# A residual stream kept channel-major instead of token-major, with every chunk's square summed by its own product in the output stages

## The chip, the cores and the metric

One Trainium2 chip, the kernel on all 8 of its cores, each on its own share of the batch: one prompt (16 meta tokens and 2048 prompt tokens) and 16 sample sequences of 4 tokens, T = 2128 tokens a core. No core waits for another. The metric is the device time of the slowest core, in microseconds (us); lower is better.

## The reference, cut to what matters

```python
D_MODEL = 1024; C_CONV = C_POOL = 512; D_FF = 2816; CONV_WIDTH = 31; EPS = 1e-6

def rmsnorm(x, g):
    xf = x.astype(jnp.float32)
    y = xf * lax.rsqrt(jnp.mean(xf * xf, axis=-1, keepdims=True) + EPS)
    ...
# per layer (DEPTH = 1)
x += 0.5 * SwiGLU_1(RMSNorm(x))
x += W_out [ ConvGroup(h) ; PoolGroup(h) ] + b_out,   h = RMSNorm(x),  z = h W_in + b_in
x += 0.5 * SwiGLU_2(RMSNorm(x))
# and the trunk ends with one final RMSNorm
```

ConvGroup is a gate, a causal depthwise convolution of width 31, a LayerNorm over channels and a swish; PoolGroup takes trailing means and a small linear map. Both run channel-major in both kernels and are not touched here beyond the places at which their steps stand between others. So there are four norms over the 1024 channels of each token: n1 and d1 and out (each ahead of a large product) and d2, the final one.

## The kernel before

The tokens are worked in two groups, G = 0 with 1024 and G = 1 with 1104 tokens. Activations that feed a product are channel-major: `xa` and `xb` hold 8 chunks of 128 channels by the group's tokens in bf16, and `h` holds the 22 chunks of the SwiGLU's hidden width. Gate and up products (`gate_up`, L502 and L507) run on tiles of tokens, 2 of 512 in group 0 and 3 of 368 in group 1. A unit is 8 gate products and 8 up products of one tile with one weight slot.

The residual x is token-major: blocks of 128 tokens by 1024 channels in f32, 17 blocks (the last has 80 tokens), in six staging buffers `stg`. Between stages it lives in DRAM as `xr`. A block goes through these steps:

- PE: `down` (L540; 2 halves of 512 channels by 22 products) or `out` (L582; 2 halves by 8 products). The tokens of `h` are the stationary operand and the weights stream by, so a product is 512 columns wide.
- DVE: `residual` (L974) adds each half from PSUM to the block.
- ACT: stores the block to `xr` (L460), takes the sum of its squares with `accum_out` (L738), and Ln and Exp of one column (L740, L742): the block's 1/rms is 128 numbers.
- DVE: `normalise` (L964) multiplies by that and by the gain, which lies as a 128x1024 table `gb1` or `gb2`.
- PE: `transpose` (L594), 8 products of 128 columns; ACT: `evacuate` (L771) copies them to `xa` or `xb`.

The order on each engine is written out by hand. PE runs gate/up of the first SwiGLU on group 0 ("gu(0,0)"), down(0,0), gu(0,1) with the input products z(0), down(0,1), z(1) with what PE does of the convolution, out(0), gu(1,0), down(1,0), out(1), gu(1,1), down(1,1): the first index is the SwiGLU, the second the group. LayerNorm of the convolution's output runs beside down(0,1) for group 0 and beside down(1,0) for group 1: copies and squares on ACT (L795, L796), products with a constant matrix (`ln_stats`), roots (L809, L811), and a swish (`ln_out`, L820), for which ACT loads another function table. Every transpose stands some products behind the step that feeds it: in out(0) and out(1) two blocks behind.

SP loads blocks of x. ACT's own queue stores them. POOL's queue loads the weights into a ring of 11 slots and adds b_out to `xr` in DRAM by 17 accumulating transfers (`add_bias`). During down(1,0) POOL stops sending weights, and goes on when the last block but one of out(1) is done:

```python
cast_until(("wd", 1, 0, 2))
e.wait_ge(pe_d.s, pe_d.at(("o", BLOCKS[1][-2], 1)))
cast_load(len(WEIGHTS))
```

## Time and profile before

| | |
|---|---|
| median of 3 runs | 1175.55 us (1175.27 to 1364.58) |
| profiled execution: its own time | 1175.59 us |
| profiled execution: span of its slowest core | 1174.0 us |
| PE busy | 1151.2 us (98%), 6356 products |
| DVE busy | 658.3 us (56%) |
| ACT busy | 409.2 us (35%) |
| POOL busy | 98.0 us (8%) |
| DMA, mean of the span | 133 GB/s |

Busy shares are of the span. The profiled execution is 1.59 us longer than its span, and within 0.1 us of the median, so times taken from it stand for the runs.

### The profile page before, as it was taken

The page shows a single profiled execution, that of the slowest core. Times are in us where ns is not written, and L with a number is a line of the kernel's source. Part 1 is how long each engine was busy: PE and PEld are TensorE (multiplying, and loading weights), DVE is VectorE, ACT ScalarE, POOL GpSimd, SP SyncE. Part 2 cuts the span into 40 slices and gives each one's busy share as a digit, 9 for nine tenths or more (in the row PEclk, how much of TensorE's full clock was granted, in tenths as well). Part 3 has the DMA queues.
Part 4 walks back from the last instruction along what each step waited for, and adds up shares of the span by engine and source line. Part 5 has one row for each costly group of instructions (what it writes and reads, how often), then busy time and mean ns, then how long its engine had stood idle before and what let it go on. Part 6 is the DMA issues. An engine that isn't in the chain of part 4 may idle for free.

```text
span 1174.0 us, 18745 instructions; the slowest of 8 cores (1170.1 to 1174.0 us)
## 1 busy us (share of the span) xinstructions
PE 1151.2 (98%) x6356; PEld 606.1 (52%) x6356; DVE 658.3 (56%) x769; ACT 409.2 (35%) x747; POOL 98.0 (8%) x176
## 2 busy tenths in 40 slices
PE   5999999999999999999999999999999999999997
PEld 4444444445566666444655444444444666666443
DVE  3133223542999999835377889999466322222222
ACT  6268511224313211243665313211476411111212
POOL 1100000010111110000100111111000100000000
PEclk8999999999999999999999999999999999999999
DMA  8999943259856564323996998666348994444231
GB/s 204 192 214 200 212 84 76 108 125 202 140 108 109 108 106 71 84 105 96 197 158 200 219 138 126 108 119 124 114 113 284 214 159 73 72 73 69 78 90 51
DMA packets 44474, 156.26 MB, mean 133 GB/s; under 512 B 5760, under 2 KB 6912, under 8 KB 44352
## 3 DMA queue, kind: packets, MB, share of 16 engines
q0 software_dynamic: 24848, 89.63, 46.6%
q1 hardware_dynamic: 13200, 43.55, 12.2%
q10 hardware_dynamic: 6336, 21.87, 4.8%
q8 instruction: 57, 0.93, 0.3%
q14 instruction: 33, 0.27, 0.1%
HBM read 209.50 MB, written 36.37 MB: 209 GB/s over the span
## 4 chain that ended last, share of the span: by engine, by line
PE 96%; DMA 2%; ACT 1%; issue 1%; SPq 0%; DVE 0%; ACTq 0%; DVEq 0%; POOLq 0%
PE psg L502 30%; PE psu L507 30%; PE psd L540 28%; PE psd L582 5%; PE pst L594 2%; DMA sb_stg<-xp 1%; DMA sb_w<-wgu 1%; ACT sb_xa L820 0%; PE psd L602 0%; PE psu L614 0%; PE psg L613 0%; PE psd L559 0%; ACT sb_xa L771 0%; DVE sb_stg L974 0%; SPq L1350 0%
## 5 line engine op out<-in xcount | busy, mean ns | idle before, releaser
L540 PE MATMUL psd<-sb_w,sb_h 128*128 128x512 bf16 (+1 forms) x1496 | 326.1, 379 | 0.0
L957 DVE TENSOR_TENSOR sb_h<-psu,sb_sg 128x368 bf16<-128x368 f32 (+1 forms) x220 | 131.7, 599 | 244.1 <-PE psu L507 226.6
L703 ACT ACTIVATE sb_sg<-psg 128x368 f32<-128x368 f32 (+1 forms) x220 | 115.6, 525 | 412.0 <-PE psg L502 389.1
L540 PEld LDWEIGHTS psd<-sb_w,sb_h 128*128 128x128 bf16 (+1 forms) x1496 | 147.6, 99 | 171.7
L502 PE MATMUL psg<-sb_xb,sb_w 128*128 128x368 bf16 x1200 | 211.5, 319 | 0.3 <-ACT sb_sg L712 0.3
L507 PE MATMUL psu<-sb_xb,sb_w 128*128 128x368 bf16 x1200 | 211.5, 319 | 0.0
L502 PE MATMUL psg<-sb_xa,sb_w 128*128 128x512 bf16 x800 | 190.3, 381 | 5.4 <-ACT sb_xa L771 3.0
L507 PE MATMUL psu<-sb_xa,sb_w 128*128 128x512 bf16 x800 | 189.4, 380 | 0.0
L738 ACT ACTIVATE sb_xn<-sb_stg 128x1024 bf16<-128x1024 f32 (+1 forms) x67 | 70.7, 1055 | 237.9 <-DVE sb_stg L974 231.6
L507 PEld LDWEIGHTS psu<-sb_xb,sb_w 128*128 128x128 bf16 x1200 | 117.4, 98 | 69.6
L502 PEld LDWEIGHTS psg<-sb_xb,sb_w 128*128 128x128 bf16 x1200 | 117.1, 98 | 70.3 <-issue 0.7
L974 DVE SCALAR_TENSOR_TENSOR sb_stg<-psd,sb_stg 128x512 f32<-128x512 f32 (+1 forms) x102 | 70.2, 690 | 139.5 <-PE psd L540 119.9
L1008 DVE SCALAR_TENSOR_TENSOR sb_xa<-sb_u,sb_consts,sb_xa 128x1024 f32<-128x1024 bf16 x104 | 129.1, 1277 | 0.0
L502 PEld LDWEIGHTS psg<-sb_xa,sb_w 128*128 128x128 bf16 x800 | 77.8, 98 | 96.4 <-issue 7.0
L507 PEld LDWEIGHTS psu<-sb_xa,sb_w 128*128 128x128 bf16 x800 | 78.5, 98 | 95.0 <-issue 1.1
L1008 DVE SCALAR_TENSOR_TENSOR sb_xb<-sb_u,sb_consts,sb_xb 128x1040 f32<-128x1040 bf16 x96 | 119.8, 1294 | 0.0
L1289 POOL DMA_DIRECT2D sb_w<-wgu x88 | 47.0, 541 | 600.4 <-PE psu L507 364.4
L964 DVE SCALAR_TENSOR_TENSOR sb_xn<-sb_stg,sb_rs,sb_gb 128x1024 bf16<-128x1024 f32 (+1 forms) x51 | 65.3, 1282 | 54.9 <-ACT sb_rs L742 52.1
L1289 POOL DMA_DIRECT2D sb_w<-wd x44 | 23.5, 534 | 289.8 <-PE psu L507 282.3
L1207 DVE SCALAR_TENSOR_TENSOR sb_stg<-sb_stg,sb_rs,sb_gb 128x1024 f32<-128x1024 f32 x16 | 20.5, 1284 | 29.3 <-ACT sb_rs L742 29.3
L594 PE MATMUL pst<-sb_ident,sb_xn 128*128 128x128 bf16 (+1 forms) x392 | 30.1, 221 | 6.6 <-DVE sb_xn L964 6.4
L594 PEld LDWEIGHTS pst<-sb_ident,sb_xn 128*128 128x128 bf16 (+1 forms) x392 | 26.0, 100 | 17.0 <-issue 7.3
(117 smaller groups left out, 565.1 us busy)
## 6 DMA issues: line engine op xcount, KB each, us to landing
sb_w<-wgu POOLq DMA_DIRECT2D x88, 512.0 KB, 14.9
sb_w<-wd POOLq DMA_DIRECT2D x44, 512.0 KB, 5.2
xr<-sb_stg ACTq DMA_DIRECT2D x32, 512.0 KB, 4.4
sb_stg<-xr SPq DMA_DIRECT2D x32, 512.0 KB, 5.3
sb_stg<-xp SPq DMA_DIRECT2D x30, 512.0 KB, 10.2
xr<-bout POOLq DMA_DIRECT2D x16, 512.0 KB, 8.8
sb_w<-win POOLq DMA_DIRECT2D x12, 512.0 KB, 16.9
yp<-sb_stg SPq DMA_DIRECT2D x8, 512.0 KB, 2.6
```

The source lines that it names most:

```text
L502: ins = e.matmul(psg[pair][:, 0:N], lhsT=gu_w(n, 0, kc), rhs=xT[G][:, kc, c0:c0 + N], start=(kc == 0), stop=(kc == KC - 1))
L507: ins = e.matmul(psu[pair][:, 0:N], lhsT=gu_w(n, 1, kc), rhs=xT[G][:, kc, c0:c0 + N], start=(kc == 0), stop=(kc == KC - 1))
L540: ins = e.matmul(psd[DNO[x] % 2][0:rows, :], lhsT=h[:, j, c0:c0 + rows], rhs=flat_w(n0, flat), start=(j == 0), stop=(j == JC - 1))
L582: ins = e.matmul(psd[DNO[x] % 2][0:rows, :], lhsT=lhs, rhs=w, start=(k == 0), stop=(k == KC - 1))
L594: ins = e.transpose(out=pst_of(v)[:, kc, 0:rows], in_=xn_t[n % NXN][0:rows, kc * 128:(kc + 1) * 128], identity=ident[0:rows, 0:rows])
L703: e.activation(out=dst[:, 0:N], in_=psg[UNIT_NO[u] % 2][:, 0:N], func=AF.Silu).then_inc(a_g.s, 1)
L738: e.activation(out=junk[0:rows, :], in_=stage(v)[0:rows, :], func=AF.Square, accum_out=ss[0:rows, n:n + 1]).then_inc(a_ss.s, 1)
L957: e.tensor_tensor(out=h[:, j, c0:c0 + N], in0=psu[UNIT_NO[u] % 2][:, 0:N], in1=sg_t[k][:, 0:N], op=ALU.mult).then_inc(v_un.s, 1)
L964: e.scalar_tensor_tensor(out=xn_t[XNO[v] % NXN][0:rows, :], in0=stage(v)[0:rows, :], scalar=rs[0:rows, n:n + 1], in1=gain[0:rows, :], op0= ...
L974: e.scalar_tensor_tensor(out=part, in0=psd[DNO[x] % 2][0:rows, :], scalar=scale, in1=part, op0=ALU.mult, op1=ALU.add).then_inc(v_x.s, 1)
L1008: ins = e.scalar_tensor_tensor(out=acc, in0=ubuf[:, c, k:k + Np], scalar=cc(C_WDW + c * CONV_W + k), in1=was, op0=ALU.mult, op1=ALU.add)
L1289: e.dma_start(out=ring[n % NW][:, :], in_=w_src(n), max_dma_last_dim=8192).then_inc(d_w[n % NW].s, 16)
```

## The change

The residual is now channel-major like everything else: x comes in as 8 chunks of 128 channels by T tokens, `xr` and y have the same shape, and a piece of work is one chunk of one tile ("a chunk": 128 channels by 512 or 368 tokens; 448, 448 and 208 in the last stage). Fifteen chunk buffers `xc` take the place of `stg`.

- `down` and `out` have the weights as the stationary operand and the tokens as the moving one. A chunk is 22 or 8 products of the tile's width.
- A norm's sum over channels is now a sum over partitions. ACT squares each chunk (`square`), DVE adds some of the squares together (`add_square`), and PE multiplies by a constant 128x128 matrix (`norm_stats`), which leaves the sum in every row of a PSUM bank `pss`. `sums_of` says which chunks go into one product. In the stages out(0) and out(1), and for the first tile of all, every chunk has a product of its own and DVE adds nothing.
- The squares that go into a product are written into four buffers `acc`, in turn; a square waits until the product that read its buffer last is done.
- `root` takes Ln and Exp of a whole tile, 128x512 or 128x368. `normalise` runs once for each chunk, with the gain as a column.
- Transposes, evacuations, the gain tables and the accumulating transfers of b_out are gone; b_out is a column in `residual`.
- POOL no longer waits for the end of out(1).

```diff
+LAST_TILES = ((0, 448), (448, 448), (896, 208))
...
+NX = 15
+NACC = 4
+NSQ = 3
...
+def sums_of(kind, G, t):
+
+    if kind == "out" or (kind, G, t) == ("n1", 0, 0):
+        return tuple((d,) for d in range(KC))
+    if kind == "n1" and G == 1:
+        return ((0, 1, 2, 3), (4, 5, 6, 7))
+    if kind == "d1" or (kind, G) == ("d2", 1):
+        return ((0, 1, 2, 3), (4, 5, 6), (7,))
+    return ((0, 1), (2, 3), (4, 5, 6), (7,))
+
...
+            def norm_stats(v, g0=0, g1=KC):
+
+                n = cols((*v, 0))[1]
+                bank = pss[VNO[v] % 2]
+                if VNO[v] >= 2 and g0 == 0:
+                    e.wait_ge(a_lg.s, a_lg.at(VISITS[VNO[v] - 2]))
+                sums = sums_of(*v)
+                for g in range(g0, min(g1, len(sums))):
+                    ch = (*v, sums[g][-1])
+                    if begins_sum(ch):
+                        e.wait_ge(a_sq.s, a_sq.at(ch))
+                    else:
+                        e.wait_ge(v_add.s, v_add.at(ch))
+                    e.matmul(bank[:, 0:n], lhsT=ones_ln[:, :], rhs=acc_of(ch)[:, 0:n], start=(g == 0), stop=(g == len(sums) - 1)).then_inc(pe_s.s, 1)
 
...
-            def down(f, b, half):
...
-                    ins = e.matmul(psd[DNO[x] % 2][0:rows, :], lhsT=h[:, j, c0:c0 + rows], rhs=flat_w(n0, flat), start=(j == 0), stop=(j == JC - 1))
...
+                    ins = e.matmul(psd[DNO[x] % 2][:, 0:N], lhsT=flat_w(n0, flat), rhs=h[:, j, c0:c0 + N], start=(j == 0), stop=(j == JC - 1))
...
             def down_phase(f, G):
                 g = ln_group(f, G)
-                done = []
-                for b, half in halves(G):
-                    down(f, b, half)
-                    if half == 0:
-                        continue
-                    done.append(b)
-                    if f == 0 and len(done) >= 2 and b < BLOCKS[G][-1]:
-                        transpose(("d1", done[-2]))
-                    t = len(done) - 1 - LN_AT[g] if g is not None else -1
-                    if g is not None and 0 <= t < len(TILES[g]):
-                        ln_stats(g, t)
+                for n, (_, _, t, d) in enumerate(chunks(f"d{f + 1}", G)):
+                    down(f, G, t, d)
+                    if t and d == 0:
+                        norm_stats((f"d{f + 1}", G, t - 1))
+                    if g is not None and n in LN_AT[g]:
+                        ln_stats(g, LN_AT[g][n])
+
+            def out_phase(G):
+                for _, _, t, d in chunks("out", G):
+                    out(G, t, d)
+                    if t and d == 1:
+                        norm_stats(("out", G, t - 1))
...
+            for g in range(KC):
+                norm_stats(("n1", 0, 0), g, g + 1)
+                warm(3)
...
+                if (j, t) == (1, 0):
+                    norm_stats(("n1", 0, 1))
+                if t == 1 and j in (9, 13, 17):
+                    norm_stats(("n1", 1, (j - 9) // 4))
...
+            def square(ch):
+
+                if ch[0] == "n1":
+                    e.wait_ge(*x_landed(ch))
                 else:
-                    e.wait_ge(v_x.s, v_x.at((v, 1)))
-                    if v[0] != "d2":
-                        store(e, v)
-                junk = xn_t[XNO[v] % NXN] if v in XNO else xn_t[n % NXN]
-                if v in XNO and XNO[v] >= NXN:
-                    e.wait_ge(pe_t.s, pe_t.at(NORMED[XNO[v] - NXN]))
-                e.activation(out=junk[0:rows, :], in_=stage(v)[0:rows, :], func=AF.Square, accum_out=ss[0:rows, n:n + 1]).then_inc(a_ss.s, 1)
-                e.wait_ge(a_ss.s, a_ss.at(v))
-                e.activation(out=sd[0:rows, n:n + 1], in_=ss[0:rows, n:n + 1], func=AF.Ln, scale=1.0 / D, bias=epsc[0:rows, 0:1]).then_inc(a_lg.s, 1)
+                    e.wait_ge(v_x.s, v_x.at(ch))
+                if begins_sum(ch):
+                    n = SNO[ch[:3], sum_of(ch)]
+                    if n >= NACC:
+                        e.wait_ge(pe_s.s, pe_s.at(SUMS[n - NACC]))
+                elif ANO[ch] >= NSQ:
+                    e.wait_ge(v_add.s, v_add.at(ADDED[ANO[ch] - NSQ]))
+                e.activation(out=square_of(ch), in_=xs(ch), func=AF.Square).then_inc(a_sq.s, 1)
+                if ch[0] in ("d1", "out"):
+                    store(e, ch)
...
+            def out_phase(G):
+                for ch in chunks("out", G):
+                    _, _, t, d = ch
+                    square(ch)
+                    if t and d == 1:
+                        root(("out", G, t - 1))
+                    if G == 1 and t == 0:
+                        if d == 0:
+                            root(("d2", 0, 1))
+                            ln_out(1, 2)
+                        if 2 <= d < 6:
+                            for i in (2 * d - 4, 2 * d - 3):
...
+            def normalise(ch):
+                kind, G, t, d = ch
+                c0, N = cols(ch)
+                gain = {"n1": C_G1, "d1": C_GM, "out": C_G2, "d2": C_GF}[kind]
+                if d == 0:
+                    e.wait_ge(a_rs.s, a_rs.at(ch[:3]))
+                    if kind == "out":
+                        e.wait_ge(a_c.s, a_c.at((G, len(TILES[G]) - 1, 3)))
...
+                    e.scalar_tensor_tensor(out=xs(ch), in0=psd[DNO[x] % 2][:, 0:N], scalar=cc(C_BO + ch[3]), in1=xs(ch), op0=ALU.add, op1=ALU.add).then_inc(v_x.s, 1)
...
+                e.tensor_tensor(out=x, in0=x, in1=square_of(ch), op=ALU.add).then_inc(v_add.s, 1)
...
+                    if t and 2 <= d < 6:
+                        normalise(("out", G, t - 1, 2 * d - 4))
+                        normalise(("out", G, t - 1, 2 * d - 3))
...
+                    if G == 1 and t == 0:
+                        if d == 0:
+                            ln_shift(1, 2)
+                        if 1 <= d < 5:
+                            normalise(("d2", 0, 1, 2 * d - 2))
+                            normalise(("d2", 0, 1, 2 * d - 1))
...
-            cast_until(("wd", 1, 0, 2))
-            e.wait_ge(pe_d.s, pe_d.at(("o", BLOCKS[1][-2], 1)))
             cast_load(len(WEIGHTS))
...
+                if n >= NX:
+                    was = CHUNKS[n - NX]
+                    e.wait_ge(v_xn.s, v_xn.at(was))
+                    if stored(was):
+                        e.wait_ge(*store_landed(was))
```

Three places show what stands in each engine's queue. In the names, `sb_xb` in `out` is the LayerNorm's output for group 1 and `sb_q` the pooled half; a number behind a name is the buffer.

PE in out(1), before: two blocks, each followed by the transposes of the block two ahead of it.

```order
L582 MATMUL psd0<-sb_xa,sb_xb 128x512 x4
L582 MATMUL psd0<-sb_xa,sb_q 128x512 x4
L582 MATMUL psd1<-sb_xa,sb_xb 128x512 x4
L582 MATMUL psd1<-sb_xa,sb_q 128x512 x4
L594 MATMUL pst0<-sb_ident,sb_xn0 128x128 x8
L582 MATMUL psd0<-sb_xa,sb_xb 128x512 x4
L582 MATMUL psd0<-sb_xa,sb_q 128x512 x4
L582 MATMUL psd1<-sb_xa,sb_xb 128x512 x4
L582 MATMUL psd1<-sb_xa,sb_q 128x512 x4
L594 MATMUL pst1<-sb_ident,sb_xn1 128x128 x8
```

PE in out(1), now: the last chunk of the first tile, the first two of the second, and then the sums of the first tile's 8 chunks.

```order
L565 MATMUL psd0<-sb_xb,sb_xa 128x368 x4
L565 MATMUL psd0<-sb_q,sb_xa 128x368 x4
L565 MATMUL psd1<-sb_xb,sb_xa 128x368 x4
L565 MATMUL psd1<-sb_q,sb_xa 128x368 x4
L498 MATMUL pss0<-sb_acc1,sb_ones_ln 128x368
L498 MATMUL pss0<-sb_acc2,sb_ones_ln 128x368
L498 MATMUL pss0<-sb_acc3,sb_ones_ln 128x368
L498 MATMUL pss0<-sb_acc0,sb_ones_ln 128x368
L498 MATMUL pss0<-sb_acc1,sb_ones_ln 128x368
L498 MATMUL pss0<-sb_acc2,sb_ones_ln 128x368
L498 MATMUL pss0<-sb_acc3,sb_ones_ln 128x368
L498 MATMUL pss0<-sb_acc0,sb_ones_ln 128x368
```

The sums take the place of the transposes, all of a tile at once, and the four `acc` buffers go round twice within them.

ACT in out(1), before: the store of a block, its square, Ln, Exp, and the evacuation of the block before the last.

```order
L460 DMA xr<-sb_stg4 128x1024 [waits v_x]
L738 ACTIVATE sb_xn2,sb_ss<-sb_stg4 128x1024 [waits pe_t]
L740 ACTIVATE sb_sd<-sb_ss,sb_epsc 128x1 [waits a_ss]
L742 ACTIVATE sb_rs<-sb_sd 128x1 [waits a_lg]
L771 ACTIVATE sb_xb<-pst0 128x8x128 [waits pe_t]
```

ACT in out(1), now, over the first chunks of the first tile, with y the output of the last tile of down(1,0) (`L429` stores to `xr`, `L437` to y).

```order
L697 ACTIVATE sb_acc3<-sb_xc9 128x368 [waits v_x,pe_s]
L429 DMA xr<-sb_xc9 128x368
L437 DMA y<-sb_xc14 128x512 [waits v_xn]
L437 DMA y<-sb_xc0 128x512 [waits v_xn]
L697 ACTIVATE sb_acc0<-sb_xc10 128x368 [waits v_x,pe_s]
L429 DMA xr<-sb_xc10 128x368
L437 DMA y<-sb_xc1 128x512 [waits v_xn]
L437 DMA y<-sb_xc2 128x512 [waits v_xn]
L697 ACTIVATE sb_acc1<-sb_xc11 128x368 [waits v_x,pe_s]
L429 DMA xr<-sb_xc11 128x368
L437 DMA y<-sb_xc3 128x512 [waits v_xn]
L437 DMA y<-sb_xc4 128x512 [waits v_xn]
```

A square now waits for PE (`pe_s`) where its buffer was used four sums earlier; the stores of that chunk, and of two chunks of y, stand behind it in the same queue.

DVE at the start, before: a block is normalised by itself, and the first gate products need four.

```order
L964 SCALAR_TENSOR_TENSOR sb_xn0<-sb_stg0,sb_rs,sb_gb1 128x1024 [waits d_gb1,a_rs]
L964 SCALAR_TENSOR_TENSOR sb_xn1<-sb_stg1,sb_rs,sb_gb1 128x1024 [waits a_rs]
L964 SCALAR_TENSOR_TENSOR sb_xn2<-sb_stg2,sb_rs,sb_gb1 128x1024 [waits a_rs]
L964 SCALAR_TENSOR_TENSOR sb_xn0<-sb_stg3,sb_rs,sb_gb1 128x1024 [waits a_rs]
L964 SCALAR_TENSOR_TENSOR sb_xn1<-sb_stg4,sb_rs,sb_gb1 128x1024 [waits a_rs]
```

DVE at the start, now, from the last chunk of the first tile to the second chunk of the second.

```order
L904 SCALAR_TENSOR_TENSOR sb_xa<-sb_xc7,sb_consts,sb_rr 128x512
L926 TENSOR_TENSOR sb_acc0<-sb_acc0,sb_sq0 128x512 [waits a_sq]
L926 TENSOR_TENSOR sb_acc1<-sb_acc1,sb_sq1 128x512 [waits a_sq]
L893 TENSOR_TENSOR sb_h<-psu0,sb_sg0 128x512 [waits a_g,pe_u]
L926 TENSOR_TENSOR sb_acc2<-sb_acc2,sb_sq2 128x512 [waits a_sq]
L893 TENSOR_TENSOR sb_h<-psu1,sb_sg1 128x512 [waits a_g,pe_u]
L926 TENSOR_TENSOR sb_acc2<-sb_acc2,sb_sq0 128x512 [waits a_sq,v_add]
L904 SCALAR_TENSOR_TENSOR sb_xa<-sb_xc8,sb_consts,sb_rr 128x512 [waits a_rs]
L904 SCALAR_TENSOR_TENSOR sb_xa<-sb_xc9,sb_consts,sb_rr 128x512
```

Two of the second tile's additions stand behind the hidden products of the first two units, and all eight of its chunks behind those additions.

## Rows read from the trace of the kernel before

**Rows 1.** The page: busy share of PE, and the chain that ended last, by engine.

```profile
PE 1151.2 (98%) x6356; PEld 606.1 (52%) x6356; DVE 658.3 (56%) x769; ACT 409.2 (35%) x747; POOL 98.0 (8%) x176
...
PE 96%; DMA 2%; ACT 1%; issue 1%; SPq 0%; DVE 0%; ACTq 0%; DVEq 0%; POOLq 0%
```

**Rows 2.** Stages: stretch, us; busy of PE, PEld, DVE, ACT, POOL; clock; DMA; GB/s.

```profile
0.00:40.10 40.10, 26.36 (x209) 18.19 (x210) 12.31 (x16) 24.76 (x46) 7.46 (x17) 0.87 0.87 191
...
185.55:264.20 78.65, 78.65 (x402) 37.11 (x401) 37.94 (x35) 18.29 (x35) 5.63 (x11) 1.00 0.40 107
...
472.82:564.87 92.05, 92.05 (x470) 44.28 (x469) 52.18 (x54) 32.52 (x62) 5.62 (x11) 1.00 0.37 101
...
615.59:646.01 30.42, 30.42 (x178) 15.25 (x178) 22.34 (x26) 17.89 (x35) 2.12 (x4) 1.00 0.64 197
646.01:800.72 154.71, 154.71 (x734) 70.98 (x732) 145.18 (x152) 38.76 (x64) 19.68 (x31) 1.00 0.82 138
800.72:880.43 79.71, 79.71 (x378) 36.78 (x376) 50.65 (x51) 37.40 (x75) 4.24 (x8) 1.00 0.51 122
880.43:916.39 35.96, 34.58 (x203) 17.39 (x201) 22.71 (x28) 24.48 (x48) 3.75 (x8) 1.00 0.84 268
916.39:1081.68 165.29, 165.29 (x1073) 104.05 (x1072) 38.04 (x68) 36.63 (x74) 11.62 (x22) 1.00 0.60 107
1081.68:1167.16 85.48, 85.47 (x397) 39.41 (x394) 23.33 (x28) 15.18 (x35) 0.53 (x1) 1.00 0.23 70
```

**Rows 3.** The chain in order of time: start, us, what; 512 wide, 368 wide, transposes.

```profile
312.29 1.73 PE psu L507 x8
314.01 1.25 PE psg L502 x8
...
626.07 0.45 PE pst L594 x8
```

**Rows 4.** The same chain at the start.

```profile
19.78 8.43 DMA sb_w<-wgu
28.21 0.14 issue
28.34 3.18 PE psg L502 x8
31.53 2.12 PE psu L507 x8
```

**Rows 5.** Timeline of DVE: start, us, operation, idle before it.

```profile
884.00 0.69 DVE L974 SCALAR_TENSOR_TENSOR sb_stg<-psd,sb_stg 128x512 f32<-128x512 f32 x1 [1.03 <-PE psd L582]
...
887.77 1.28 DVE L974 SCALAR_TENSOR_TENSOR sb_stg<-psd,sb_stg 128x512 f32<-128x512 f32 x2
```

**Rows 6.** Timeline of ACT beside down(1,0), out(1) and gu(1,0).

```profile
843.30 0.50 ACT L795 ACTIVATE sb_sg<-sb_xb 128x368 bf16<-128x368 f32 x1
843.70 0.50 ACT L796 ACTIVATE sb_sg<-sb_xb 128x368 bf16<-128x368 f32 x1
...
859.52 1.28 ACT L820 ACT_TABLE_LOAD   x1
860.82 0.69 ACT L820 ACTIVATE sb_xb<-sb_xb,sb_consts 128x368 bf16<-128x368 f32 x1
...
861.42 1.85 ACT L820 ACTIVATE sb_xb<-sb_xb,sb_consts 128x368 bf16<-128x368 f32 x3
...
897.32 0.33 ACTq L460 DMA_DIRECT2D xr<-sb_stg  x1
897.75 1.06 ACT L738 ACTIVATE sb_xn<-sb_stg 128x1024 bf16<-128x1024 f32 x1 [1.19 <-DVE sb_stg L974]
...
650.93 0.60 ACT L703 ACTIVATE sb_sg<-psg 128x512 f32<-128x512 f32 x1
```

**Rows 7.** DMA issues in out(1): count, KB each, median us to landing.

```profile
sb_stg<-xr SPq DMA_DIRECT2D x9, 512.0 KB, 5.6
...
sb_w<-wgu POOLq DMA_DIRECT2D x8, 512.0 KB, 24.5
yp<-sb_stg ACTq DMA_DIRECT2D x2, 512.0 KB, 3.3
```

773 lines of the change are left out of this document (315 added, 458 removed).

## The prediction

> **What bounds the kernel now.** I read the page first: PE is busy 98% of the span and makes up 96% of the chain that ended last [rows 1]. So the end moves by what PE has to do and by what PE waits for, and nothing else counts by itself. The table by stage says where PE has slack: after the start it is busy all the time in every stage shown but out(1), where 1.4 us are missing [rows 2]. Then the price of a product, from the chain: 8 products of 512 columns take 1.73 us, so one takes 0.216; 8 of 368 columns take 1.25 us, one 0.156; 8 transposes take 0.45 us [rows 3]. The straight line through the two widths gives 0.189 for 448 columns and 0.089 for 208 (between a transpose's 0.056 and 0.156).
>
> I sum against the profiled execution, 1175.6 us, which is the median.
>
> **PE's own work.** 43 of the 51 sets of transposes stand in full stages; each that goes saves 0.45. In their place stand sums.
> - gu(0,0): nine sets of transposes (4.1) go, six sums of 368 columns (0.9) come: -3.1.
> - down(0,0): six sets (2.7) go, three sums of 512 (0.65) come: -2.05. gu(0,1): -0.25.
> - down(0,1): 396 products of 512 columns cost 85.5; 528 of 368 cost 82.3, since the last block's 80 tokens no longer pay for 128. Seven sets (3.15) go, six sums (0.9) come: -5.4. z(1): -0.4.
> - out(0): six sets (2.7) go, eight sums of 512 (1.73) come: -1.0. gu(1,0): two sets go, eight sums come: +0.8.
> - down(1,0): had no transposes, gets four sums: +0.9.
> - out(1): 24 chunks of 1.25, four sums of 512, sixteen of 368 are 33.3, against a stage of 35.96 [rows 2]: -2.7. gu(1,1): +0.5.
> - down(1,1): 352 products of 0.189, 176 of 0.089 and six sums are 83.4, against 85.5: -2.1.
>
> Together -14.8. If PE waited for nothing new, the time would be 1161.
>
> **What PE will wait for.** The norm of a tile used to be spread over four small blocks; now it is one chain through four engines for a whole tile: last residual, square, sums, Ln and Exp, eight normalisations. Its steps have rows: an operation of DVE on 512 columns takes 0.69, or 0.60 in a row (two take 1.28) [rows 5]; an ACT operation takes 0.60 on 512 and 0.50 on 368 columns, 0.40 apart; another table costs 1.28; a store issued between two ACT operations holds ACT's sequencer 0.43 (897.32 to 897.75) [rows 6]. An addition of two bf16 squares has no row. It reads and writes no more than the 0.69 operation, so I bound it by 0 and 0.69 and take 0.69; only one stands on the path.
>
> - *Start, +4.0.* The second unit waits for its weights until 28.2 and then runs at the lower clock, 3.18 and 2.12 where 1.73 is the rule [rows 4]. A 512 KB table no longer goes ahead of them; at this stretch's 191 GB/s [rows 2] that is 0 to 2.7 us, I take 1.3. So the second unit ends at 32.3. Then, where the third unit used to wait only for an evacuation (the stretch ends at 40.10 with that unit done [rows 2]): hidden product 0.69, the last addition 0.69, last two sums 0.43, table 1.28, Ln 0.60, Exp 0.60, and eight gate products that follow the eight normalisations 0.60 apart, then the up products: 32.3 + 4.3 + 4.8 + 1.7 is 43.1, and with some 0.1 for each hand-over about 44.1. Between +1 (if the weights come 2.7 earlier and ACT loads its table while it waits) and +6.
> - *Stalls in the down stages and their followers.* For d1 the chain has a whole chunk, 22 products, to hide in; I cost it at 0.2 in gu(0,0) and 0.2 to 0.3 each in gu(0,1) and z(1). In down(1,0) the LayerNorm's products stand a fixed number of chunks after ACT's eight copies, which 0.40 each [rows 6] and a y store between them delay: +0.95, between 0 and 3.
> - *out(0), +1.3, and gu(1,0), +1.05.* A tile has 8 sums and 4 buffers. Squares 4 to 7 wait for sums 0 to 3, which PE issues only two chunks into the next tile; then PE stands at sums 4 to 7 while ACT makes those four squares. Four squares 0.60 apart are 2.4 and a hand-over, against the 8 sums' own 1.73, of which the first is needed to start.
> - *out(1), +12.* Its chunks are 8 products, 1.25 us, where those of a down stage are 22, and ACT has most to do here. (a) The last tile of d2 needs its square for the four sums behind the first chunk, but ACT has the LayerNorm's swish in front: table 1.28, first 0.69, three more 1.85, around Ln and Exp with a table of their own [rows 6]. The square is done about 5.0 after the last down product, when PE has been ready since 1.9: 3.1. (b) DVE then has two normalisations for each residual, 2 x 0.60 + 0.5 = 1.7 against 1.25 a chunk, for four chunks, after a wait for Ln and Exp: 2.3. (c) There are fifteen chunk buffers, so the last chunk of the first tile loads into the buffer of the first chunk of y: normalise, issue, 3.3 to land, issue, 5.6 to land [rows 7], some 10 us in all beside seven chunks of 1.25: 3.0, between 0 and 5. (d) Squares 4 to 7 of the first tile wait for the sums as in out(0), and each has three stores issued behind it, 3 x 0.43 = 1.3 between two squares: 2.5. (e) The same twice more with fewer stores: 1.1. So the stage takes 33.3 + 12 = 45.3 where it took 35.96: +9.3.
> - *gu(1,1), +1.0; tail, +0.2.* The last tile's chain stands between its first gate and up products and its sums wait again; at the end eight short normalisations take the place of a block's.
>
> DVE, at 56%, gives back the same work in smaller pieces and stays hidden but for gu(1,0), where it is busy 145.18 of 154.71 [rows 2]; the eight normalisations of the last tile there, 4.8, replace two of blocks. POOL's 17 accumulating transfers are off the path and nothing follows from their end. SP's loads are half as large and twice as many.
>
> The sum, work and waits: start and gu(0,0) +1.1, down(0,0) -2.0, gu(0,1) -0.1, down(0,1) -5.4, z(1) -0.1, out(0) +0.3, gu(1,0) +1.9, down(1,0) +1.8, out(1) +9.3, gu(1,1) +1.5, down(1,1) -2.1, tail +0.2: +6.4. That is **1182 us**. What is saved is the transposes; what is paid is mostly one stage of 36 us.
>
> A load or store of 184 KB here has no row; the 512 KB ones land in 3.3 to 5.6 [rows 7], and I took these unchanged for (c). The Trainium skill ("DMA: Bandwidth & Descriptors", section "Bandwidth") measures 0.95 us for 64 KB and 6.15 us for 1 MB, so a transfer pays by size as well as a fixed part. By that the small transfers land sooner, (c) would be near its lower end, and the sum would be about 1179.
>
> **Rivals.**
> 1. *The waits hide.* If PE runs ahead in the sums' place, and ACT keeps up, only the work counts: 1161. For it: PE is the bound now, and ACT at 35% [rows 1] has room on average. Against: the order is fixed, and PE stands at each wait. Waits of half the size I give would make 1172.
> 2. *Slower: loads in out(1).* POOL no longer waits for the end of out(1), so weights of 512 KB, which take 24.5 us to land when they meet the stage's traffic at 268 GB/s [rows 2, 7], run in its midst. Chunks from o7 on can load only when a buffer's y has landed, sixteen chunks in about two rounds of buffers. At 5.6 a load the rounds cost what (c) and (b) say. Each us more costs two: at 14 us it is +17 on the forecast, 1199, the point from which the kernel is slower; at 24.5 it is 1220.
> 3. *The clock.* It stood at the lower level of 1.2 GHz in part when PE came back from the wait at 28.34: two sets of 8 products took 3.18 and 2.12 where 1.73 is the rule [rows 3, 4], 1.85 us more. Eight or so new waits of 1 to 4 us could each bring that; two to four do by my guess, 4 to 7 us: 1187. Against: the idle 1.4 us in out(1) left its clock at 1.00 [rows 2]. The Trainium skill ("TensorE: Matmul & The Clock Gate", section "A second HAM failure mode: psum-queue depth-cycling") tells of a kernel whose short idles between groups of products made the clock swing and lost time; by that the clock would fall in out(1), and this rival would be the case.
>
> **How the numbers follow.** Forecast 1182, from 1170 to 1193: 0.70. Rival 1 at 1161: 0.08. Rival 2 from 1199 up: 0.10. Rival 3, 1183 to 1194: 0.12. A range from 1166 to 1198 leaves out most of rival 1 and rival 2, less than 2 in 10. A measurement of this kernel tells some 2% (23.5 us) from no change: faster means below 1152, which only savings beyond PE's own work would bring, 0.02; slower means above 1199: 0.09; the rest, 0.89.
>
> **What would show it.** In the profile after: 8 transposes' rows gone, down(0,1) near 86.6 us, down(1,1) near 83.4; out(1) near 45, with idle time of PE ahead of the sums that a square of ACT ends, and ahead of `out` products that a residual ends; the third unit done near 44. I am wrong if out(1) stays under 38 (rival 1), if PE's waits there end on loads of more than 10 us (rival 2), or if the clock of out(1) is below 0.95 (rival 3).

## The result and the profile after

The changed kernel takes 1203.98 us (median, 1201.46 to 1205.39), the kernel before, run beside it, 1175.41: ratio 1.0243, interval 1.0221 to 1.0265. It is slower. The forecast was 1182 with a range up to 1198; the sign of the sum was right, +6.4, and the size was not, +28.6. In some executions the cores of a die run slower and the time is some per cent longer; the medians of the experiments below are those of the other executions.

The page of the profile after (span 1203.6 us): busy time of each engine, and the chain that ended last.

```profile
PE 1155.9 (96%) x6350; PEld 619.4 (51%) x6350; DVE 689.4 (57%) x945; ACT 346.4 (29%) x611; POOL 82.5 (7%) x159
...
PE 89%; ACT 3%; DMA 3%; issue 2%; DVE 2%; ACTq 1%; SPq 0%; DVEq 0%; POOLq 0%
```

PE is busy 4.7 us more than before [rows 1], although the forecast had it fall by 14.8 (of which 1.4 was idle time of out(1)), and it is idle for 48 us where it was for 23. PE's share of the chain fell from 96% to 89%, and other engines and DMAs took it.

The stages of after, with the columns of [rows 2]: start, down(0,0), down(0,1), out(0), gu(1,0), down(1,0), out(1), gu(1,1), down(1,1) and the tail.

```profile
0.00:47.67 47.67, 29.59 (x157) 14.80 (x158) 14.38 (x27) 19.34 (x28) 7.41 (x17) 0.82 0.93 178
...
190.19:266.81 76.62, 76.62 (x357) 34.76 (x356) 38.76 (x47) 12.08 (x18) 5.81 (x11) 1.00 0.56 121
...
475.44:562.87 87.43, 87.00 (x553) 53.68 (x551) 55.31 (x83) 26.80 (x50) 5.81 (x11) 1.00 0.50 110
...
613.35:645.53 32.18, 30.63 (x137) 13.18 (x138) 19.78 (x26) 10.00 (x16) 1.38 (x3) 1.00 0.44 137
645.53:805.53 160.00, 157.56 (x726) 71.08 (x724) 143.79 (x155) 38.16 (x63) 12.39 (x24) 0.99 0.62 112
805.53:887.40 81.87, 81.08 (x383) 37.00 (x381) 53.20 (x62) 30.23 (x56) 7.94 (x15) 1.00 0.61 106
887.40:943.88 56.48, 42.35 (x214) 21.87 (x213) 31.11 (x51) 24.39 (x40) 0.53 (x1) 0.88 0.87 232
943.88:1111.22 167.34, 166.44 (x1066) 104.06 (x1064) 39.73 (x74) 35.82 (x73) 11.09 (x21) 1.00 0.49 89
1111.22:1194.65 83.43, 83.43 (x537) 50.72 (x534) 27.39 (x55) 15.49 (x28) 0.53 (x1) 1.00 0.23 63
1194.65:1203.60 8.95, 0.42 (x3) 0.10 (x1) 3.23 (x9) 1.19 (x3) 0.00 (x0) 0.64 0.69 144
```

Set against [rows 2], the down stages are where the forecast put them (-2.0, -4.6, +2.2, -2.1 against -2.0, -5.4, +1.8, -2.1). Five stretches are not: the start +7.6 (forecast +4.0), out(0) +1.8 (+0.3), gu(1,0) +5.3 (+1.9), the tail +2.1 (+0.2), and above all out(1) +20.5 (+9.3). In out(1) PE is idle 14.1 us. Its products, 33.3 us by the forecast's prices, take 42.35 at a clock of 0.88; at a clock of 1.00 they take 35.56 (run 14).

PE's timeline in out(1): start, us, instruction, count, and in brackets the idle time before it with what ended it.

```profile
892.40 0.38 PE L498 MATMUL pss<-sb_acc,sb_ones_ln 128*128 128x512 bf16 x1 [3.13 <-ACT sb_acc L697]
...
894.26 1.43 PE L565 MATMUL psd<-sb_xb,sb_xa 128*128 128x368 bf16 x4
...
903.59 1.33 PE L565 MATMUL psd<-sb_xb,sb_xa 128*128 128x368 bf16 x4 [3.63 <-DVE sb_xc L912]
...
909.61 0.79 PE L565 MATMUL psd<-sb_xb,sb_xa 128*128 128x368 bf16 x4
```

The first wait is (a) of the prediction to the tenth: 3.1 for the last square of d2. Behind the long waits four products take up to 1.43 us, the lower level, where 0.79 is the upper; behind waits of 0.45 or less they take 0.78, once 1.05. The wait of 3.63 ends on a residual (L912). The waits of PE and of DVE in this stage (total us, times, longest) come first here, then DVE's residuals of the third and the fourth chunk.

```profile
PE pss L498 <- ACT sb_acc L697: 8.3, 9, 3.1
PE psd L565 <- DVE sb_xc L912: 5.5, 7, 3.6
...
DVE sb_xc L912 <- DMA sb_xc<-xr: 7.1, 5, 3.1
```

```profile
897.81 0.60 DVE L912 SCALAR_TENSOR_TENSOR sb_xc<-psd,sb_consts,sb_xc 128x368 f32<-128x368 f32 x1 [0.67 <-DMA sb_xc<-xr]
...
902.85 0.60 DVE L912 SCALAR_TENSOR_TENSOR sb_xc<-psd,sb_consts,sb_xc 128x368 f32<-128x368 f32 x1 [3.11 <-DMA sb_xc<-xr]
```

DVE waits for loads. The load of the fourth chunk was issued at 886.7 and took 15.9 us to land, that of the third 19.3. The DMA view from 871.9 to 892, when most of the first tile's loads are issued, says what else was moving: the queue of POOL (q0; packets, MB, share of the 16 engines), then the issues.

```profile
q0 software_dynamic: 607, 2.22, 67.4%
...
sb_w<-wgu POOLq DMA_DIRECT2D x5, 512.0 KB, 16.0
y<-sb_xc ACTq DMA_DIRECT2D x4, 248.0 KB, 17.3
sb_xc<-xr SPq DMA_DIRECT2D x5, 184.0 KB, 17.0
```

In order, the eight loads of the first tile took 17.0, 21.2, 19.3, 15.9, 14.5, 10.5, 6.9 and 2.9 us. The last of the weights issued up to here lands at 905.5, and no load issued behind that takes much more than 6. The last of the eight, which is the chunk of term (c), waits for a y to leave its buffer; both stand in the chain:

```profile
898.99 8.59 DMA y<-sb_xc
907.69 2.87 DMA sb_xc<-xr
```

Over the whole stage (q1 is SP's queue) the median of a load is 5.4, which hides the late ones:

```profile
q1 hardware_dynamic: 3614, 4.83, 35.4%
...
q0 software_dynamic: 509, 1.82, 19.0%
...
sb_xc<-xr SPq DMA_DIRECT2D x20, 184.0 KB, 5.4
y<-sb_xc ACTq DMA_DIRECT2D x8, 256.0 KB, 5.5
```

1.82 MB of POOL's weights pass through out(1), where the old wait let 0.23 through.

### The profile page after: what moved, and what is told of

Read it like the earlier page. It is cut to its first block, busy times and chain, and to the rows that moved or that the text cites. A ratio compares the mean times of both kernels' runs of the same rounds, so it can differ in the third digit from the quotient of the medians.

```text
span 1203.6 us, 18919 instructions; the slowest of 8 cores (1197.8 to 1203.6 us)
## 1 busy us (share of the span) xinstructions
PE 1155.9 (96%) x6350; PEld 619.4 (51%) x6350; DVE 689.4 (57%) x945; ACT 346.4 (29%) x611; POOL 82.5 (7%) x159
## 4 chain that ended last, share of the span: by engine, by line
PE 89%; ACT 3%; DMA 3%; issue 2%; DVE 2%; ACTq 1%; SPq 0%; DVEq 0%; POOLq 0%
PE psu L479 30%; PE psg L472 30%; PE psd L526 24%; PE psd L565 3%; DMA sb_xc<-x 1%; PE pss L498 1%; ACT sb_acc L697 1%; DMA y<-sb_xc 1%; DMA sb_w<-wgu 1%; ACT L707 0%; DVE sb_xc L912 0%; DVE sb_xb L904 0%; ACTq L429 0%; ACT sb_rr L707 0%; PE psd L575 0%
## 5 line engine op out<-in xcount | busy, mean ns | idle before, releaser
L526 PE MATMUL psd<-sb_h,sb_w 128*128 128x512 bf16 (+3 forms) x1760 | 319.3, 343 | 0.4 <-DVE sb_xc L914 0.3
L526 PEld LDWEIGHTS psd<-sb_h,sb_w 128*128 128x128 bf16 x1760 | 170.6, 98 | 146.9 <-issue 1.1
L472 PE MATMUL psg<-sb_xa,sb_w 128*128 128x512 bf16 x800 | 193.7, 384 | 13.9 <-DMA sb_w<-wgu 9.3
L479 PE MATMUL psu<-sb_xa,sb_w 128*128 128x512 bf16 x800 | 193.0, 385 | 0.0
L914 DVE SCALAR_TENSOR_TENSOR sb_xc<-psd,sb_xc 128x512 f32<-128x512 f32 (+3 forms) x80 | 48.1, 601 | 133.5 <-PE psd L526 133.5
L697 ACT ACTIVATE sb_acc<-sb_xc 128x512 bf16<-128x512 f32 (+3 forms) x90 | 50.0, 564 | 165.9 <-DVE sb_xc L914 92.7
L697 ACT ACTIVATE sb_sq<-sb_xc 128x368 bf16<-128x368 f32 (+3 forms) x70 | 38.2, 546 | 136.0 <-DVE sb_xc L914 135.8
L912 DVE SCALAR_TENSOR_TENSOR sb_xc<-psd,sb_consts,sb_xc 128x368 f32<-128x368 f32 (+1 forms) x40 | 26.2, 658 | 38.0 <-PE psd L565 30.6
L904 DVE SCALAR_TENSOR_TENSOR sb_xa<-sb_xc,sb_consts,sb_rr 128x512 bf16<-128x512 f32 x48 | 33.0, 747 | 21.2 <-ACT sb_rr L709 21.2
L904 DVE SCALAR_TENSOR_TENSOR sb_xb<-sb_xc,sb_consts,sb_rr 128x368 bf16<-128x368 f32 x72 | 40.4, 595 | 6.1 <-ACT sb_rr L709 6.1
```

Source lines behind the costliest of these rows:

```text
L472: ins = e.matmul(psg[pair][:, 0:N], lhsT=gu_w(n, 0, kc), rhs=xT[G][:, kc, c0:c0 + N], start=(kc == 0), stop=(kc == KC - 1))
L479: ins = e.matmul(psu[pair][:, 0:N], lhsT=gu_w(n, 1, kc), rhs=xT[G][:, kc, c0:c0 + N], start=(kc == 0), stop=(kc == KC - 1))
L526: ins = e.matmul(psd[DNO[x] % 2][:, 0:N], lhsT=flat_w(n0, flat), rhs=h[:, j, c0:c0 + N], start=(j == 0), stop=(j == JC - 1))
L697: e.activation(out=square_of(ch), in_=xs(ch), func=AF.Square).then_inc(a_sq.s, 1)
L904: e.scalar_tensor_tensor(out=dst, in0=xs(ch), scalar=cc(gain + d), in1=rr[:, 0:N], op0=ALU.mult, op1=ALU.mult).then_inc(v_xn.s, 1)
L912: e.scalar_tensor_tensor(out=xs(ch), in0=psd[DNO[x] % 2][:, 0:N], scalar=cc(C_BO + ch[3]), in1=xs(ch), op0=ALU.add, op1=ALU.add).then_inc( ...
```

## The experiments

Theories. **L (loads):** POOL's weights, no longer held back, slow the stores and loads of out(1), and the rounds of the fifteen buffers set the stage. **B (buffers):** four `acc` buffers for eight sums make PE wait for squares. **C (clock):** the waits themselves are as forecast, and the lower clock behind them is the excess. (In the expectations theory A is what is called B here, and their B is ACT's queue at the start of out(1).) All times are medians; differences are to after's 1203.98 unless said otherwise. The kernel before, run beside each, stayed within 1175.4 to 1176.4.

**1. e1_acc8: eight buffers for the squares of the output stages.**

```diff
+        out_t = acc_t + cbf_t + csq_t
...
-            return acc_t[SNO[ch[:3], sum_of(ch)] % NACC]
+            return out_t[slot((ch[:3], sum_of(ch)))]
```

> Only the number of buffers for the squares of the output stages is changed, from four to eight, so that no square there waits for a sum of its own tile. Theory A (the four buffers are a large part): PE's idle time ahead of sums 4 to 7 goes, which in the changed kernel's trace is 3.6 and 1.6 us in out(1), 2.3 in gu(1,0), 1.0 in gu(1,1) and 0.2 in out(0), and with it the slow products that follow (2.90 for the up products of gu(1,0) where 1.73 is the rule, some 1 us behind each of the two in out(1)): 9 to 14 us, so about 1192. The stores of y no longer stand behind a square that waits, so the loads behind them come earlier too, 1 to 3 us. Rival L (the loads and stores of out(1) set its pace): the idle time moves from the sums to the residuals, and the kernel stays within 4 us of 1204.

Measured 1198.63, ratio 1.0191 (1.0174 to 1.0209): -5.4. The gain is in out(0) (30.35), gu(1,0) (155.54) and gu(1,1) (165.8); out(1) stays at 55.85. There PE waits for one square only, that of (a), and DVE waits longer for loads (7.1 in after):

```profile
DVE sb_xc L923 <- DMA sb_xc<-xr: 11.8, 5, 6.1
```

So B holds outside out(1), and inside it one wait took the other's place.

**2. e2_added: the output stages sum as d1 does**, in three products, DVE adding.

```diff
-    if kind == "out" or (kind, G, t) == ("n1", 0, 0):
+    if (kind, G, t) == ("n1", 0, 0):
...
-    if kind == "d1" or (kind, G) == ("d2", 1):
+    if kind in ("d1", "out") or (kind, G) == ("d2", 1):
```

> The output stages sum as the stages d1 do: DVE adds the squares, three products a tile instead of eight. Theory A: the buffers are enough again (three of four), so the waits go as with eight buffers, and PE has five products a tile less, 2 x 5 x 0.216 + 3 x 5 x 0.156 = 4.5 us: 1186 to 1192. What speaks against: five additions of 0.43 us for each tile on DVE, 6.5 us of 128 in the two stages, which in out(1) stand between residuals; if DVE is what paces out(1), the stage gets 2 to 6 us longer than with eight buffers. Rival L: within 4 us of 1204 less 4.5, 1196 to 1204.

Measured 1202.18, ratio 1.0220 (1.0205 to 1.0236): -1.8, little beside the spread of after's own runs, and out(1) is 57.89. How a tile is summed is not what sets out(1).

**3. e3_hold: POOL waits again until the last chunk but one of out(1).**

```diff
+            cast_until(("wd", 1, 0, 2))
+            e.wait_ge(pe_d.s, pe_d.at(out_seq(1)[-2]))
             cast_load(len(WEIGHTS))
```

> POOL again sends no weights of the last stage but one from the middle of down(1,0) to the end of out(1), as it did before the change. Rival L in its stronger form (these weights are what makes the loads of x late in out(1)): out(1) gets at least 5 us shorter, 1199 or less, and the 8.6 us landing of a store of y there falls to about 4. Theory A: the weights move 2.65 MB in the 64 us around the stage and are not what it waits for: within 2 us of 1204.

Measured 1201.05, ratio 1.0214 (1.0199 to 1.0229): -2.9. The window of out(1) and its DMA issues:

```profile
889.64:939.34 49.70, 38.81 (x213) 20.73 (x212) 30.59 (x51) 24.41 (x41) 0.53 (x1) 0.93 0.65 195
```

```profile
xr<-sb_xc ACTq DMA_DIRECT2D x20, 184.0 KB, 2.3
sb_xc<-xr SPq DMA_DIRECT2D x17, 184.0 KB, 4.0
y<-sb_xc ACTq DMA_DIRECT2D x8, 256.0 KB, 3.5
```

And the 20 us ahead of the stage (869 to 889.64), in which the first seven loads of the first tile are issued and land:

```profile
y<-sb_xc ACTq DMA_DIRECT2D x6, 248.0 KB, 2.3
sb_xc<-xr SPq DMA_DIRECT2D x7, 184.0 KB, 2.8
```

These seven took 6.9 to 21.2 in after. out(1) loses 6.8 us, and the idle time, the slow products and the DMA share all fall. But gu(1,1) grows from 167.3 to 170.3: its first sums wait for squares (B). L holds for the stage, and B takes part of it back.

**4. e4_ln_late: the last two swishes of the LayerNorm behind the fourth chunk of out(1).**

```diff
-                    ln_out(1, 1)
...
-                            ln_out(1, 2)
...
+                        if d == 3:
+                            ln_out(1, 1)
+                            ln_out(1, 2)
```

> The LayerNorm's last two swishes of group 1, with their table, move on ACT from between the last two chunks of down(1,0) and the first of out(1) to behind the fourth chunk of out(1). Theory B (ACT's queue is what out(1) waits for at its start): the wait of 3.1 us for the square of the last chunk of down(1,0) falls under 1, y's first store is issued about 5 us earlier than at 898.99, and the waits for loads that follow, 3.6 + 0.4 + 0.2 + 0.5 us, fall under 2; with the clock that fell at both, 6 to 9 us, so about 1196. What speaks against: the swishes, some 6 us with their table, then stand ahead of the fifth square; if the buffers are what matters (theory A), the idle time goes from the start of out(1) to its eighth chunk and the kernel stays within 3 us of 1204.

Measured 1204.81, ratio 1.0246 (1.0229 to 1.0263): +0.8, no change that counts. The first wait of 3.1 is gone, and PE waits longer for a residual whose load takes 20.4 us to land:

```profile
899.50 1.39 PE L565 MATMUL psd<-sb_xb,sb_xa 128*128 128x368 bf16 x4 [4.94 <-DVE sb_xc L913]
```

So (a) is real as a wait, and taking it away gains nothing while the loads are late.

**5. e5_filled: idle time of PE in out(1) filled with products of 128 columns** that nobody reads.

```diff
+                if v == ("d2", 0, 1) and g == 3:
+                    warm(48)
+                if v in (("out", 1, 0), ("out", 1, 1)) and g >= 4:
+                    warm(14 if v[2] == 0 else 7)
```

> PE gets products of 128 columns whose results nobody reads in the places where it stood still in out(1): 48 ahead of the sum that waited 3.1 us, 14 ahead of each of the sums 4 to 7 of the first tile, 7 ahead of each of the second's, in all 7.4 us of them at 0.056; no wait is taken away. Theory C (a part of the loss is the clock, which falls when PE stands still): the products behind these places run at the rule's 0.156 again, where the changed kernel's trace has 4.8 us for 2.3 chunks, 2.45 for one and 4.2 for two, 4 to 5 us too much in all; out(1) gets 2 to 5 us shorter and its granted clock goes from 0.88 to above 0.94. Rival L: the time saved behind the first place only makes PE reach the loads earlier; out(1) gets at most 2 us shorter while the clock still rises. If the clock has nothing to do with idling: no change in the products, and out(1) longer by what of the 7.4 us does not fit the waits, 1 to 3 us.

Measured 1204.12, ratio 1.0237 (1.0222 to 1.0253): nothing gained. The window of out(1):

```profile
887.76:943.63 55.87, 44.92 (x346) 27.90 (x345) 30.88 (x51) 24.39 (x41) 0.53 (x1) 0.94 0.86 237
```

The clock rises from 0.88 to 0.94, and the stage is no more than 0.6 us shorter. C falls as the cause while the loads are late: products that run faster arrive earlier at the same loads, and DVE waits 9.3 us for them where it waited 7.1. What the clock costs once the loads are in time is not shown by this run.

**6. e6_start: the second tile's squares each in a product of their own**, with root and normalisation ahead of the second unit.

```diff
-    if kind == "out" or (kind, G, t) == ("n1", 0, 0):
+    if kind == "out" or (kind, G, t) in (("n1", 0, 0), ("n1", 0, 1)):
...
-                if (j, t) == (1, 0):
+                if (j, t) == (0, 0):
                     norm_stats(("n1", 0, 1))
```

> Only the start is changed: the second tile's eight squares come right behind the first tile's on ACT, each has a product of its own, and sums, root and normalisations stand ahead of the second unit, which waits for its weights anyway. The theory is that the chain of the second tile behind the second unit costs all of the start's +7.6: then the third unit ends near 39 instead of 47.7, and the kernel is at 1195 to 1197. Rival: the loads of x are late, or the clock is low whatever PE does there; then the third unit ends past 43 and the kernel stays above 1200.

Measured 1198.86, ratio 1.0193 (1.0176 to 1.0210): -5.1. The third unit is done at 37.7 instead of 47.67, and its products run at full rate. About half comes back in gu(0,0), where ACT stands at a square of group 1 whose x has not come, and PE at ACT:

```profile
PE psg L472 <- ACT sb_sg L663: 4.6, 1, 4.6
...
ACT sb_acc L697 <- DMA sb_xc<-x: 11.4, 1, 11.4
```

**7. e7_acc8_hold: the edits of 1 and 3 together.**

```diff
+        out_t = acc_t + cbf_t + csq_t
...
+            e.wait_ge(pe_d.s, pe_d.at(out_seq(1)[-2]))
```

> Eight buffers and POOL's hold together. With eight buffers alone out(1) kept its length (55.9) although no sum waits, since a store of y took 8.4 us to land and the load behind it 7.4; with the hold alone it went from 56.5 to 49.7, the rest being sums that wait. Theory A+L (each hides what the other gives): out(1) at 44 to 47, the other gains of the eight buffers kept: 1184 to 1190. If they only add: 1204 - 5.4 - 2.9 = 1196.

Measured 1191.02, ratio 1.0123 (1.0108 to 1.0138): -13.0, more than 5.4 and 2.9 added. The window of out(1):

```profile
884.37:930.72 46.35, 38.13 (x213) 21.28 (x212) 30.77 (x51) 25.45 (x43) 0.53 (x1) 0.93 0.70 208
```

DVE waits 0.5 us for loads in place of 11.8. That 46.35 stands where the forecast had 45.3 is luck in part: 45.3 held 3.6 us for (d) and (e), the buffers that this run takes away, and it had PE busy for 33.3 and idle for 12, where 38.13 and 8.2 are measured. Against e1 the stage is 9.5 us shorter and the kernel 7.6: that is the price of the dropped wait once the buffers don't hide it.

**8. e8_acc8_hold_start: 7 with the edit of 6.**

```diff
+    if kind == "out" or (kind, G, t) in (("n1", 0, 0), ("n1", 0, 1)):
```

> Eight buffers, POOL's hold and the changed start. The start's gain lies in a stage that the others don't touch, so it adds: 7 to 8 us below the kernel without it, 1176 to 1183, the kernel before's time or little above. If the clock or the loads at the start rule, it is no better than the kernel without it.

Measured 1186.25, ratio 1.0088 (1.0071 to 1.0105): -4.8 against 7, near the 5.1 of run 6, and less than expected. out(1) is 48.67, 2.3 more than in 7, and DVE waits for loads again, where 7 has 0.5:

```profile
DVE sb_xc L919 <- DMA sb_xc<-xr: 9.3, 4, 4.4
```

No weights move there; the chain goes through a y of 5.0 us and a load of 7.5 behind it. Why these land later than in 7 was not settled.

**9. e9_queue: 8 with both late swishes behind the sixth chunk of out(1).**

```diff
+                        if d == 5:
+                            ln_out(1, 1)
+                            ln_out(1, 2)
```

> The kernel with eight buffers, POOL's hold and the changed start, and on ACT both late swishes moved behind the sixth chunk of out(1). What is left of out(1) there is one wait of 3.1 us for the square of the last chunk of down(1,0), slow products behind it (1.9 us too much), four waits of 0.43 for residuals, and 2.5 and 0.8 us at the second tile. Theory B (ACT's queue): the first wait falls under 0.5 us and its slow products go, 4 to 5 us, and out(1) takes 41 to 44 us. Against: the swishes, 6.4 us with their table, stand ahead of the squares of chunks 6 and 7, which may cost the second tile's start 1 to 4 us. 1180 to 1186.

Measured 1184.49, ratio 1.0075 (1.0055 to 1.0094): -1.8 against 8, where the same kind of edit brought nothing in 4. The wait of (a) is gone, PE waits 4.8 us for a swish in its place, and out(1) is 46.98. DVE's waits for loads are gone as well, so the gain is not shown to be that of (a).

**10. e10_y_aside: 1, without the wait, the last tile of d2 normalised into idle space of `h`**, so that no load waits for its y.

```diff
+            if ch[:3] == ("d2", 0, 1):
+                return h32[:, ch[3] * 512:(ch[3] + 1) * 512]
...
-                    if stored(was):
+                    if stored(was) and was[:3] != ("d2", 0, 1):
```

> Eight buffers and no hold, and the y of the last tile of down(1,0) is written beside, into the space of the hidden products, which is idle in out(1), so that a load of x into its buffer waits for the normalisation alone and not for y to land. Theory L, first form (the link that costs is the landing of y, 8.4 us there): the wait of 5 us ahead of out(1)'s eighth chunk goes and the stage falls from 55.9 to 47 to 51. Second form (the loads themselves are slow, since weights run beside them): the wait shrinks by no more than 2 us, and the stage stays above 53.

Measured 1194.45, ratio 1.0159 (1.0139 to 1.0179): -4.2 against 1. The loads behind the last tile's y now start early and all together, and meet everything else. The DMA issues of out(1):

```profile
sb_xc<-xr SPq DMA_DIRECT2D x20, 184.0 KB, 12.7
...
y<-sb_h ACTq DMA_DIRECT2D x8, 256.0 KB, 13.9
```

Cutting the link from y to load takes 3.0 us off the stage (52.83), between the two forms that were expected and near the second; putting the wait back instead takes 9.5 off (run 7). Most of the excess is the traffic, not this link.

**11. e11_before_free: the kernel before, without POOL's wait.**

```diff
             cast_until(("wd", 1, 0, 2))
-            e.wait_ge(pe_d.s, pe_d.at(("o", BLOCKS[1][-2], 1)))
             cast_load(len(WEIGHTS))
```

> The kernel before the change, without POOL's hold and otherwise as it was. If weights in out(1) harm a stage of this traffic by themselves, out(1) gets longer than 36 us here too, by 3 to 7 us, and the kernel takes 1179 to 1183. If they harm only the changed kernel, whose loads follow a store that has to land, the kernel stays within 2 us of 1175.6.

Measured 1190.99 against 1176.03, ratio 1.0133 (1.0113 to 1.0153): +15.0, twice the most that was expected. The window of out(1), then its DMA issues, which answer to [rows 7], and PE's largest wait:

```profile
880.02:930.12 50.10, 38.47 (x201) 18.22 (x200) 22.33 (x28) 24.69 (x48) 0.90 (x2) 0.93 1.02 243
```

```profile
sb_stg<-xr SPq DMA_DIRECT2D x9, 512.0 KB, 11.2
xr<-sb_stg ACTq DMA_DIRECT2D x8, 512.0 KB, 19.3
```

```profile
PE psd L582 <- DVE sb_stg L974: 11.2, 5, 5.6
```

The stage grows by 14.1, from 35.96, with nothing else changed. The DMA engines have no free time (1.02), a load lands in 11.2 where it took 5.6, a store in 19.3 where it took 5.1, and PE waits for residuals. L is shown in the kernel before too. The Trainium skill ("DMA: Bandwidth & Descriptors", section "Issuing engines are not separate DMA queues") says that transfers issued by different engines run on the same 16 DMA engines and interleave; the trace agrees, since POOL's weights double the landing time of SP's loads.

**12. e12_together: 9 with y aside as in 10.**

```diff
+            if ch[:3] == ("d2", 0, 1):
+                return h32[:, ch[3] * 512:(ch[3] + 1) * 512]
...
+                        if d == 5:
+                            ln_out(1, 1)
+                            ln_out(1, 2)
```

> All that helped or should: eight buffers, hold, start, the swishes moved, y aside. If the waits of out(1) are the three that were named (buffers, loads behind y, ACT's queue), the stage comes to 38 to 43 us and the kernel to 1174 to 1182, the time of the kernel before or up to 7 us more. If they go and the stage stays above 44, something not named paces it, and DVE with its residuals and normalisations, 1.7 us for a chunk of 1.25, is the next.

Measured 1185.64, ratio 1.0084 (1.0066 to 1.0101): no better than 9. PE waits 7.1 us for the swish (4.8 in 9), which comes too late for the tile that reads it:

```profile
PE psd L583 <- ACT sb_xb L776: 7.1, 1, 7.1
```

**13. e13_queue2: 8 with one swish behind the third and one behind the seventh chunk.**

```diff
+                        if d == 2:
+                            ln_out(1, 1)
+                        if d == 6:
+                            ln_out(1, 2)
```

> As the kernel with eight buffers, hold, start and late swishes, but the first swish stands behind the third chunk of out(1) and the second behind the seventh. With both behind the sixth, PE stood 7.1 us at the second tile's first product, which waits for the swish, and gave back what the start of the stage had gained. If ACT's queue is the rest of the loss, both waits go and out(1) takes 40 to 43 us, the kernel 1177 to 1181. If DVE's pace or the loads take over, the stage stays at 45 to 47.

Measured 1183.05, ratio 1.0060 (1.0041 to 1.0078): -3.2 against 8, in runs from 1181.09 to 1186.27. In the slowest of them, which was profiled, out(1) is 46.97 and not 40 to 43: the wait for the swish is gone, and DVE waits 6.8 us for one load.

**14. e14_queue2_aside: 13 with y aside.**

```diff
+            if ch[:3] == ("d2", 0, 1):
+                return h32[:, ch[3] * 512:(ch[3] + 1) * 512]
```

> The same with y written aside, so that no load waits for y to land. With the hold a store of y lands in some 3.5 us and no wait for a load of more than 0.5 us was left, so this gives nothing, at most 1 us; if loads behind y take over once the swishes are out of the way, it gives 2 to 4 us.

Measured 1180.61, ratio 1.0035 (1.0022 to 1.0048): -2.4 against 13, as expected if loads behind y take over, and the best of the channel-major kernels. The window of out(1) and PE's waits in it:

```profile
878.56:921.64 43.08, 35.56 (x213) 19.74 (x212) 30.41 (x51) 22.77 (x41) 0.53 (x1) 1.00 0.71 223
```

```profile
PE psd L583 <- DVE sb_xc L928: 4.3, 7, 1.4
PE pss L516 <- ACT sb_sg L715: 2.6, 1, 2.6
```

The clock is at 1.00, and no wait ends on a load. What is left is DVE's pace, two normalisations and a residual for each of four chunks, which come 1.83 us apart where their products take 1.25, and the last square of the first tile, which stands behind the second swish on ACT (2.6).

**15. e15_added_clean: 13 with the sums of 2 and four buffers**, for the part of the change that gives each square its own product.

```diff
-    if kind == "out" or (kind, G, t) == ("n1", 0, 0):
+    if (kind, G, t) in (("n1", 0, 0), ("n1", 0, 1)):
...
-    if kind == "d1" or (kind, G) == ("d2", 1):
+    if kind in ("d1", "out") or (kind, G) == ("d2", 1):
```

> The same hold, start and order of swishes with four buffers, and the squares of the output stages added on DVE into three products a tile. Between this and the kernel with eight products and eight buffers stands only who adds. By PE's work the added form saves 4.5 us; by DVE it costs 25 additions of 0.43 us. If PE's work rules, it is 3 to 5 us faster; if DVE's pace of 1.7 us a chunk rules out(1), each tile's five additions lengthen it by 1 to 2 us and the two forms come out within 2 us of each other.

Measured 1187.07, ratio 1.0095 (1.0079 to 1.0112): 4.0 slower than 13, against the expectation. out(0) takes 31.3 where 13 takes 30.1, and gu(1,0) 158.6 where 13 takes 155.6, and in gu(1,0) the three products wait 1.1 us for DVE's additions and 1.1 for a square. So eight products with eight buffers are better than three with four; with four buffers for both, the two forms are not told apart (1.8, run 2 against after).

**16. e16_last: 14 with last tiles of 496, 480 and 128 tokens.**

```diff
-LAST_TILES = ((0, 448), (448, 448), (896, 208))
+LAST_TILES = ((0, 496), (496, 480), (976, 128))
```

> With y aside, and the last stage's tiles 496, 480 and 128 wide instead of 448, 448 and 208. The tail behind the last product, 8.95 us in the changed kernel against 6.84 before, has eight normalisations of 208 columns at 0.35 to 0.44; at 128 columns they are shorter by a quarter or so. 0.5 to 1.5 us faster than with the wider last tile; PE's work is the same within 0.3 us.

Measured 1184.67, ratio 1.0068 (1.0052 to 1.0085): 4.1 slower than 14, where a gain was expected. The load of the last chunk waits for a y to leave its buffer and lands at 1174.76, 2.1 us behind PE's last `down` product; in the chain:

```profile
1166.70 2.07 DMA y<-sb_xc
...
1168.89 5.87 DMA sb_xc<-xr
```

From that product to the end it takes 10.2 us, in 14 8.0. The other half of the loss was not taken apart.

## Why the prediction was wrong

**PE's own work was right outside out(1).** Each down stage and gu(0,0) came within 0.8 us of its term, and the sets of transposes and the sums were priced as the trace has them.

**The step that failed is the term of out(1)**, +9.3 forecast and +20.5 measured, and in it the price of the loads. (c) took 3.3 us for a y and 5.6 for a load from [rows 7], a stage in which POOL's queue moved 0.23 MB, and let only the last chunk of the first tile wait. The seven loads ahead of it had no term at all. The same change takes POOL's wait away; I knew that and made it a rival with 0.10. With the weights moving, these seven took 6.9 to 21.2 us, and the last four stores of y ahead of them 13.7 to 21.2; with the weights held back (run 3) all seven take 2.2 to 3.5 and have landed before the stage begins.

So rival 2 was the case, and its sign came too: PE's longest wait for a residual, 3.63, stands behind a load of 15.9 us. Its price, 1199 at 14 us a load, is near the 1204 measured, but by luck in part: it was reckoned with sixteen chunks at that landing, six were over 10, and other stages lost time as well. Its other figure, 24.5, was misread: the eight weights of [rows 7] were issued from 912.6 on, when before's out(1) was nearly over, and landed in gu(1,1).

Run 3 and runs 7 against 1 put the dropped wait at 6.8 and 9.5 us of the 11.2 that the stage was off. By run 3, 4.4 remain (49.70 against 45.3): 2.2 because the products take 35.56 at full clock and not 33.3, 3.3 because they take 38.81 at that run's clock of 0.93, less 1.1 of idle time forecast too much.

**The clock** fell as rival 3 feared, to 0.88 in out(1), which was that rival's sign (below 0.95), and the sum had no term for it. Yet run 5 shows that it was not the bound while the loads were late. The Trainium skill ("TensorE: Matmul & The Clock Gate", section "HAM oscillation — how this bites in real kernels") tells of a kernel in which waits for DMAs between groups of products bring the clock down for the products behind them; the trace agrees, four products at 1.43 us for 0.79 behind the wait of 3.63, which a load ends. In run 14, with 7.5 us of idle time in the stage and no wait above 2.6, the clock stands at 1.00.

**The idle time of out(1)** was nearly right as a number, 12 forecast and 14.1 measured, with (a) 3.1 and 3.1. But a wait taken away did not make the stage shorter: runs 1 and 4 each removed one, others grew, and the stage stayed at 56 to 57.

**Page or row for (c).** By the page of the Trainium skill that the prediction cites ("DMA: Bandwidth & Descriptors", section "Bandwidth"), smaller transfers land sooner, and the sum would be 1179. With the weights held back this came out for loads (184 KB took 4.0 us in out(1) of run 3, 512 KB 5.6 in [rows 7]) and not for y (3.5 against 3.3). With the weights moving, 184 KB took 17.0 at the median. The measurement decides.

**Three smaller misses.** gu(1,0), +3.4 over its term, and out(0), +1.5: four buffers, as run 1 shows (155.54 and 30.35, where the forecast had 156.6 and 30.7), with one wait of 1.75 for a square and slow products behind it in gu(1,0). The start, +3.6: I gave it 1.3 us for weights that come earlier, but the chain still ends their wait at 28.60 (before: 28.34); the eight normalisations take 5.39 and not 4.8; and I let the products behind them run at full rate, whose up products take 2.83 us:

```profile
28.60 2.36 PE psg L472 x8
...
44.84 2.83 PE psu L479 x8
```

Run 6 shows both that this is the start's and that half of it is given back. The tail, +1.9: its eight normalisations take 2.86 us, where the last step of before's last block takes 0.72; the rest was not taken apart.

**What stays open.** Run 14 is still 4.3 us behind the kernel run beside it. By its trace, set against before, down(0,0), down(0,1) and down(1,1) with the tail are 7.8 shorter together; start and gu(0,0) are 2.7 longer, down(1,0) 2.1 and out(1) 7.1, and the rest is within a microsecond. So what the transposes gave is spent in out(1), where DVE sets the pace, at the start and in down(1,0). One rival was not tested: SP's loads go in packets of 1.3 KB in after's out(1) (4.83 MB in 3614) and of 3.6 KB in before's (4.52 MB in 1248), and whether that makes them land later by itself no run shows. No channel-major version measured here beats the kernel before.

## What to carry to other kernels

- A line that holds back a queue is an edit of its own, even in a rewrite: price it first, by what would flow in the stage it guarded. This one line costs 15.0 us in the kernel before, 7.6 in run 7's, and 2.9 in after, by what is late next.
- A landing time holds for the traffic that it was measured in, and a median over a stage can hide the loads that matter: look up the ones that a wait ends on. With a ring of buffers, write down the round (normalise, store lands, load lands) for every chunk, also for those whose buffers come free in the stage before.
- Where several waits run side by side, ask which ends last, and expect nothing from removing another.

## What the hardware showed that I had not expected

- Weights in POOL's queue beside a stage of loads and stores: 512 KB stores take 19.3 us to land and loads 11.2 (run 11; 5.1 and 5.6 without them), and 184 KB loads 17.0 (after; 2.8 in run 3).
- Filling PE's waits with products that nobody reads brings the clock from 0.88 to 0.94 and no time, while loads are late (run 5).
- The addition of two bf16 squares, bounded by 0 and 0.69 in the prediction, takes 0.42 us; count, then total and mean ns, in the groups of after:

```profile
L926 DVE TENSOR_TENSOR sb_acc<-sb_acc,sb_sq 128x512 bf16<-128x512 bf16 x22 | 9.3, 422 | 9.5 <-ACT sb_sq L697 9.5
```
